# Closing sums of the gathered rows spread over four value units, and an early constant copy on ScalarE, in a hybrid encoder step

**Profiler page.** How to read it: one execution, slowest core, us unless ns; L and a number is a source line. 1 busy time by engine, 2 the same in 40 slices (tenths; PEclk the granted TensorE clock), 3 DMA queues, 4 the chain that set the end, 5 groups by cost and what they waited for, 6 DMA issues and landing times.

```text
span 1479.3 us, 25091 instructions
## 1 busy us (share of the span) xinstructions
PE 1446.6 (98%) x8568; PEld 1323.9 (90%) x8568; DVE 1240.4 (84%) x2516; ACT 629.1 (43%) x845; POOL 885.9 (60%) x552
## 2 busy tenths in 40 slices
PE   6998989999999999999999999999999999999997
PEld 6998989999999999999999999888888888888886
DVE  7999884799999999677788852799999999999985
ACT  6334543233333333466666754333333333333332
POOL 4687433557688888766766776355555555555500
PEclk9999999999999999999999999999999999999999
DMA  4222313748699999879999999999999999999961
GB/s 178 100 71 71 104 43 108 248 145 304 200 331 325 340 326 339 298 274 367 366 366 355 374 359 410 358 369 387 380 406 386 401 387 394 375 408 385 380 229 69
DMA packets 120259, 433.35 MB, mean 293 GB/s; under 512 B 12384, under 2 KB 12640, under 8 KB 118528
## 3 DMA queue, kind: packets, MB, share of 16 engines
q1 hardware_dynamic: 62592, 212.88, 40.2%
q0 software_dynamic: 46080, 167.79, 30.0%
q10 hardware_dynamic: 11520, 51.93, 8.7%
HBM read 379.34 MB, written 52.69 MB: 292 GB/s over the span
## 4 chain that ended last, share of the span: by engine, by line
PE 82%; DMA 1%; DVE 1%; issue 1%; POOL 0%; ACT 0%; DVEq 0%; ACTq 0%; SPq 0%
PE ps_unit L845 34%; PE ps_misc L914 24%; PE ps_unit L914 12%; PE ps_unit L820 6%; PE ps_misc L880 3%; PE ps_misc L785 1%; DMA gates_even<-gates_dram 1%; PE ps_misc L789 0%; POOL w_lo L513 0%; PE ps_unit L772 0%; PE ps_misc L910 0%; DVE rows L1705 0%; DVE gate_parts L1594 0%; DVE gate L1547 0%; PE ps_unit L910 0%
## 5 line engine op out<-in xcount | busy, mean ns | idle before, releaser
L513 POOL TENSOR_TENSOR w_lo<-raw,w_hi 128x1024 fp32r<-128x1024 f32 x172 | 416.3, 2422 | 209.7 <-issue 128.9
L577 POOL DMA_INDIRECT rows<-v_rows,expert x160 | 258.8, 1617 | 234.6 <-DVE sums L1459 161.2
L845 PE MATMUL ps_unit<-mov_hi,w_hi 128*128 128x384 f32 x1024 | 351.6, 343 | 1.6 <-POOL w_lo L513 1.6
L845 PE MATMUL ps_unit<-mov_lo,w_hi 128*128 128x384 f32 x1024 | 345.1, 337 | 0.0
L845 PE MATMUL ps_unit<-mov_hi,w_lo 128*128 128x384 f32 x1024 | 344.5, 336 | 0.0
L960 ACT ACTIVATE w_hi<-raw 128x1024 fp32r<-128x1024 f32 x300 | 315.4, 1052 | 47.4 <-ACT act_ring L1133 33.7
L1449 DVE CUSTOM_DVE_ANT_0 rows<-rows,ps_unit 128x1024 f32<-128x1024 f32 x160 | 190.4, 1213 | 29.4 <-DMA rows<-u_rows,expert 29.0
L1177 ACT ACTIVATE prod_hi<-prod 128x384 fp32r<-128x384 f32 x128 | 67.3, 526 | 335.5 <-PE ps_unit L914 329.8
L845 PEld LDWEIGHTS ps_unit<-mov_hi,w_hi 128*128 128x128 f32 x1024 | 192.4, 188 | 2.1 <-ACT w_hi L960 1.9
L845 PEld LDWEIGHTS ps_unit<-mov_lo,w_hi 128*128 128x128 f32 x1024 | 192.5, 188 | 0.0
L845 PEld LDWEIGHTS ps_unit<-mov_hi,w_lo 128*128 128x128 f32 x1024 | 192.2, 188 | 0.0
(11 more groups left out here) (255 smaller groups left out, 2561.9 us busy)
## 6 DMA issues: line engine op xcount, KB each, us to landing
raw<-stream SPq DMA_DIRECT2D x300, 512.0 KB, 6.0
acts_dram<-act_ring ACTq DMA_DIRECT2D x64, 384.0 KB
gates_dram<-gates ACTq DMA_DIRECT2D x12, 2048.0 KB, 10.9
acts_in<-acts_dram SPq DMA_DIRECT2D x32, 768.0 KB, 8.7
gates_even<-gates_dram SPq DMA_DIRECT2D x12, 1024.0 KB, 13.1
gates_odd<-gates_dram SPq DMA_DIRECT2D x12, 1024.0 KB, 13.1
rows<-u_rows,expert POOLq DMA_INDIRECT x160, 7.0
rows<-v_rows,expert POOLq DMA_INDIRECT x160, 8.4
```

What stands on the lines that cost most here:

```text
L513: nc.gpsimd.tensor_tensor(w_lo[:, j, :], raw[:, j, :], w_hi[:, j, :].bitcast(F32), ALU.subtract).then_inc(lo_made, 1)
L577: nc.gpsimd.indirect_dma_start(out=rows[:, n % ROWS_RING, :], out_offset=None, in_=table, in_offset=bass.IndirectOffsetOnAxis(ap=expert[:, ...
L845: last = nc.tensor.matmul(dense_psum(j), w[:, j, k * P:(k + 1) * P], m[:, k, 0:DENSE], start=(k == 0 and n == 0), stop=(k == KC - 1 and n ...
```

**Old kernel.**

- median of three runs: 1481.31 us
- the profiled execution's own time: 1481.05 us
- its span: 1479.3 us
- TensorE (PE) busy: 1446.6 us, 98% of the span
- VectorE (DVE) busy: 1240.4 us, 84%
- ScalarE (ACT) busy: 629.1 us, 43%
- TensorE's share of the chain that ended last: 82%
- granted TensorE clock from 1450 to 1456 us: 1.00
- granted TensorE clock from 1460 to 1463.5 us: 0.53
- granted TensorE clock from 1463.5 to 1474 us: 1.00
- ScalarE's copy w_hi of unit 127: starts at 1453.05 us, takes 1.05 us
- the four part loads (rows<-sums_x): issued from 1439.14 us over 2.90 us
- first TensorE matmul: 7.91 us

**Computes.**

```python
def trunk(x, ...):
    y, ha, hb = token_mixers(rmsnorm(x, norm_mix_g), ...)   # w_in, two causal convolutions, w_out
    h = x + y
    x = h + peer(rmsnorm(h, norm_ffn_g), w_q, sub_keys, u_experts, v_experts)
    return rmsnorm(x, final_norm_g), ...

def peer_tokens(xt, w_q, sub_keys, u_experts, v_experts):
    # top 16 x top 16 of 128 + 128 keys, of these pairs the top 16, per head (8 heads)
    gate = softmax(top_s)
    u, v = u_experts[e], v_experts[e]                       # 16384 experts of 1024 channels
    act = gelu(einsum('td,thkd->thk', xt, u))
    return einsum('thk,thkd->td', gate * act, v)
```

**Change tried.** Three things move in iterations of the value loop. VectorE's three additions of the packed parts, all in iteration 124 before, stand in 122, 124 and 126 now; the sum of squares over them goes from 124 to 126; the scaling of the packed rows goes from 126 to 127. ScalarE's square root for the packed rows goes from 125 to 127. At the start of ScalarE's program a copy of 128x1 is added, which waits for the two constants that GpSimd writes first, and stands ahead of the wait for the parameters. Nothing is dropped from the computation.

```diff
@@ build
+        first_copy = sb("first_copy", [P, 1])
@@ scalar
             act.dma_start(par[:], params).then_inc(params_in, 16)
+            act.wait_ge(consts_made, 2)
+            nc.scalar.activation(first_copy[:], eps[:], ACT.Copy)
             act.wait_ge(params_in, 16)
@@ scalar
-                if v == LAST_SUM + 5:
+                if v == LAST_SUM + 7:
                     act.wait_ge(row_sum_made, 2)
                     nc.scalar.activation(row_std[0:PACKED, 1:2], row_sum[0:PACKED, 1:2], ACT.Sqrt, bias=eps[0:PACKED],
                                          scale=1.0 / D).then_inc(row_std_made, 1)
@@ vector
-                if v == LAST_SUM + 4:
+                parts = [rows[0:PACKED, g, :] for g in range(PARTS)]
+                if v in (LAST_SUM + 2, LAST_SUM + 4):
+                    a = v - LAST_SUM - 2
                     dve.wait_ge(parts_in, 16 * PARTS)
-                    parts = [rows[0:PACKED, g, :] for g in range(PARTS)]
-                    for a, b in ((0, 1), (2, 3), (0, 2)):
-                        if a == 0 and b == 2:
-                            settle()
-                        step(nc.vector.tensor_tensor(parts[a], parts[a], parts[b], ALU.add))
+                    step(nc.vector.tensor_tensor(parts[a], parts[a], parts[a + 1], ALU.add))
+                if v == LAST_SUM + 6:
+                    settle()
+                    step(nc.vector.tensor_tensor(parts[0], parts[0], parts[2], ALU.add))
                     settle()
                     nc.vector.tensor_tensor_reduce(out=parts[1], in0=parts[0], in1=parts[0], scale=1.0, scalar=0.0,
                                                    op0=ALU.mult, op1=ALU.add, accum_out=row_sum[0:PACKED, 1:2]
                                                    ).then_inc(row_sum_made, 1)
-                if v == LAST_SUM + 6:
+                if v == LAST_SUM + 7:
                     dve.wait_ge(row_std_made, 2)
                     step(nc.vector.reciprocal(row_rstd[0:PACKED, 1:2], row_std[0:PACKED, 1:2]))
                     settle()
```

**Outcome.** Change in run time: -0.2%.

The changed kernel takes 1479.10 us, median of 12 executions, against 1481.32 us, median of 12, of the kernel before on the same chips: ratio 0.998, 95% interval 0.9971 to 0.9988. That is 2.2 us less, 0.15%, where 5.9 us were forecast; the time lies above the stated range. The change stays within 0.2%, to which the prediction gave a chance of 0.07.

A forecast was written before the change was run, and what follows sets the result against it. TensorE was taken to bound the kernel; 4.8 us at the end (3.16 us gap, 1.65 us clock) plus 1.1 us at the start gave 5.9 us, so 1475.4 us, range 1473.8 to 1477.4 us.

The forecast's parts named there:

- The gap near the end: Near the end TensorE waits 3.00 us for VectorE's split of unit 127; its next matmul pair would start 3.16 us earlier.
- The slow clock behind that gap: Five matmul pairs behind the gap take 3.98 us at clock 0.53; without the gap no fall, giving back 1.65 us.
- The start: At the kernel's start the early copy takes ScalarE's 1.28 us table load out of the way, gaining 1.1 us.
- The strongest way to no gain: Part loads land too late for iteration 122, gap and slow clock stay, waits for x eat the start: 1481.5 us.

**Why the prediction was right at the end and wrong at the start.**

**The main cause.** The change consists of two parts that work against each other. Spreading the closing work over the value units gains 4.9 us (alone: 1475.88 us against 1480.77 us). The early copy on ScalarE, meant to take a table load of 1.28 us off the start, costs 3.1 us (the two parts together 1478.96 us, the spread alone 1475.88 us; the copy alone 1483.99 us, 3.2 us over the kernel before). Two costs were found that the prediction did not have. TensorE arrives earlier at a wait that ends almost as late as ever, waits longer, and gets half the clock behind it; and the 128x1 tile that the copy writes moves other tiles by 32 bytes, by which every value matmul takes 0.2331 instead of 0.2322 us. With the wait filled by 20 extra matmuls the whole change took 1476.69 us, and with the copy writing into an existing tile, half clock and all, 1476.65 us, 4.7 us less than the kernel before. Either step alone thus takes back most of the 3.1 us, and both together no more (1476.73 us), so the two costs are shown, but not how they share the 3.1 us.

**The gap near the end, forecast 3.16 us: right.** The prediction said that VectorE was late with the low part of unit 127 because three additions and a sum of squares stood ahead of it, and that with one addition ahead TensorE would not wait. The wait is gone from the trace, the addition in iteration 122 fits into idle time, and the split of unit 127 starts directly behind the one addition, at 1458.16 us.

**The slow clock behind that gap, forecast 1.65 us: right.** Behind the 3.0 us wait the granted clock had been at half, and pairs of matmuls 0.85 to 0.90 us apart; after the change they are 0.465 us apart throughout. Gap and clock were forecast at 4.8 us. With the spread closing work alone they measured 4.9 us by medians, and 4.8 us in the traces over TensorE's last 168 matmuls.

**The start, forecast a gain of 1.1 us that "TensorE's continuous work carries to the end": wrong, and this is the step that failed.** TensorE's first matmul did start 1.33 us earlier. But TensorE's work is not continuous there: within its second unit of weights it waits for the sum of squares, which goes through ScalarE's squares and VectorE's additions. ScalarE's squares stand behind the copy of the second weights, for which ScalarE waited 0.55 us in the changed kernel; it began its squares at 13.92 us, 0.54 us later than before. VectorE's additions end late because two of the six take 2.7 us instead of 0.7 us beside GpSimd's splits of two units of weights, and the last of these splits ended at 24.64 us after the change and at 24.61 us before; this is read from the traces, not tested apart. The sum came only 0.8 us earlier while TensorE came 2.1 us earlier. So the wait of TensorE, 1.61 us before, became 2.89 us; a second profile of the same kernel has 3.3 us. The granted clock was at 1.2 GHz instead of 2.4 GHz from 25.6 to 29.0 us, which took 1.6 us; TensorE, 2.06 us ahead at its 81st matmul, was 0.79 us behind at its 201st. With 20 extra matmuls laid into that wait the clock stayed full and the kernel took 1476.69 us, 2.3 us less. The prediction had priced this very mechanism at the end of the kernel, from the same trace, and not looked for it at the start. Of the ten profiled executions, five waited 2.2 to 3.6 us for the squares and all five fell to half clock; five waited 0 to 1.6 us and none did. The long waits came in all four profiles with the early copy and nothing laid into the wait, and in one of the four without the copy (2.2 us, with the spread closing work alone): the copy is not the only thing that can bring a long wait about.

**The new tile, not in the sum at all: a second missing term.** The prediction put no cost on the added copy. Its tile of 4 bytes per partition displaces all tiles placed behind it by 32 bytes, among them the operands that TensorE reads in the gate stage and in the value units. With the copy writing into an existing tile, TensorE did 1723 value matmuls in 400 us, as before; with an unused tile and no copy it did 1716, as in the changed kernel. Counted in the traces, the shift gives back 0.6 us in the gate stage and costs 2.0 us in the value units, 1.4 us in all; with the unused tile the kernel had a ratio to the kernel before of 0.9977, without it 0.9964, with intervals that overlap. The Trainium skill, "SBUF — State Buffer", section "Operand start alignment", says that a float32 operand may start at any multiple of 4 bytes, and that this is about legality, not speed. All places tried here are legal by that rule, and the speed did differ: 0.2322, 0.2331 and 0.2287 us a matmul at shifts of 0, 32 and 64 bytes (with two unused tiles and no copy the kernel took 1467.15 us).

**The strongest way to no gain, named at 1481.5 us: not what happened.** It had the part loads land too late for iteration 122; they did not, and the gap near the end closed. It also had waits for x eat the start. Input did hold the start back, but it was the second weights that ScalarE waited for, and the gain went at the wait for the squares.

**What stays open.** How the 3.1 us are shared. Filling the wait was worth 2.3 us with the new tile in place, but only 0.2 us (beside the kernel before on each chip) without it; leaving out the tile was worth 2.9 us with the wait unfilled, 0.8 us with it filled, and 1.1 us where there was no copy. Each of these is a difference of medians whose ratios have intervals of 0.0009 to 0.0014, 1.3 to 2.1 us, to either side, and executions differ in how early input lands: at the 201st matmul the profiles with the copy and an unfilled wait are 0.4 to 1.5 us behind the kernel before, but the one of the spread work alone is 1.4 us behind as well. A third cost was not ruled out. Near 145 us TensorE has another wait, and the half clock behind it lasted longer, for 0.8 to 1.3 us of loss, in four of the six profiles with the copy and in one of the four without; as it came and went between two profiles of the same kernel, these are too few to say whether the copy brings it on. What the early start would be worth with nothing against it is open too: with both costs taken away the sum of squares was out 0.55 us earlier than before, but the extra matmuls held TensorE up until 26.09 us. Which of the moved tiles sets the pace was not tried apart; nor were other shifts.

**What to carry to other kernels.**

An earlier start of the engine that bounds the kernel is worth only what the next wait on its path moves too; if that wait grows, the granted clock can fall behind it and turn the gain into a loss, so look for what the engine does until every such wait, and weigh filling it with work. When a change adds or drops a tile, however small, compare the matmuls per microsecond of the long stages in both traces before explaining anything else: here 32 bytes cost 1.4 us by the traces, where the start was meant to gain 1.1 us, and 64 bytes were worth about 9 us, more than all the rest of the change.

**What the runs showed of the hardware that was not expected.**

- The time from one float32r matmul of 512 columns to the next, at a full granted clock and with no wait, hung on where the tiles behind a 128x1 tile lie: 0.2322 us, 0.2331 us (32 bytes on) and 0.2287 us (64 bytes on), in four, five and one profiled executions, without an exception. The stage of 384-column matmuls, whose operands had not moved, ran alike: the 2201st to the 4001st matmul took 309.4 us in nine of the ten profiles, at all three places, and 311.4 us in one with a stretch of half clock in it.
- VectorE's low part of x, 771 to 772 ns a piece, took up to 2911 ns where GpSimd ran its own subtraction over two tiles at the same time. In the kernel before the piece of 2911 ns began at 14.31 us, GpSimd's split ran from 13.61 to 16.63 us, and the piece ended 0.6 us behind it. The additions of the squares, 0.7 us a piece, took 2.7 us beside such a split in the same way:

```profile
L1254 DVE SCALAR_TENSOR_TENSOR mov_lo<-hid,par,mov_hi x8: 771/772/2911, 7.0 to 14.3; 128x544 fp32r<-128x544 f32 x8
```

  The Trainium skill, "SBUF — State Buffer", section "SBUF: two separate sides", says that VectorE with two inputs in SBUF and GpSimd that reads SBUF take one pair of ports in turn, each for its whole instruction; the trace of the kernel before agrees, as that piece did not end before GpSimd's split had.
